# Casting the last stage's weights to bf16 in DRAM during the first stage

## What was changed

Six DRAM tensors are added, bf16 copies of the gate columns of w_in, of w_branch_a, w_branch_b, w_out, w_ff1 and w_ff2. Stage 1 fills them with 64 casting DMAs from DRAM to DRAM, issued on GpSimd's queue behind stage 1's own weight loads. They have a semaphore group of their own ("bg"), which the barriers ahead of stages 2 to 4 leave out and the one ahead of stage 5 takes in. Stage 5 loads its weights from the copies, without a cast, on SyncE's queue.

```diff
-                     for q in ("sp", "pool", "act")}
+                     for q in ("sp", "pool", "act", "bg")}
+        self.include_bg = False
...
-            barrier = self.barrier_vals
+            barrier = [(sm, v) for (sm, v, grp) in self.barrier_vals if grp != "bg" or self.include_bg]
...
-            stage1(nc, P, NT, x_loc, w_in, norm1_g, proj, projT, ident)
+            stage1(nc, P, NT, x_loc, w_in, norm1_g, proj, projT, ident,
+                   precast=([(wg_bf, w_in[:, NRES:DPROJ], D), (pa_bf, w_pa, 512), (pb_bf, w_pb, 512), (wo_bf, w_out, D),
+                             (ff1_bf, w_ff1, D), (ff2_bf, w_ff2, 4 * D)] if "s5" in stages else []))
...
+            P.include_bg = True
+            stage5(nc, P, NT, x_loc, ya, yb, wg_bf, norm1_g, norm2_g, pa_bf, pb_bf, wo_bf, ff1_bf, ff2_bf, out, ident)
...
             P.dma("pool", W[:, k, :], w_in[k * 128:(k + 1) * 128, 0:NRES], writes=[("W", k)])
         P.dma("sp", g1T[:], norm1_g.rearrange("(c p) -> p c", p=128), writes=["g1T"])
+        for (dst, src, rows) in precast:
+            for r in range(0, rows, 128):
+                P.dma("pool", dst[r:r + 128, :], src[r:r + 128, :], writes=[("precast", id(dst), r)], semgrp="bg")
...
-            P.dma("pool", Wg[:, k, :], w_in[k * 128:(k + 1) * 128, NRES:DPROJ], writes=[("Wg", k)])
-            P.dma("pool", Wo[:, k, :], w_out[k * 128:(k + 1) * 128, :], writes=[("Wo", k)])
+            P.dma("sp", Wg[:, k, :], w_in[k * 128:(k + 1) * 128, :], writes=[("Wg", k)])
+            P.dma("sp", Wo[:, k, :], w_out[k * 128:(k + 1) * 128, :], writes=[("Wo", k)])
         for k in range(4):
-            P.dma("pool", PA[:, k, :], w_pa[k * 128:(k + 1) * 128, :], writes=[("PA", k)])
-            P.dma("pool", PB[:, k, :], w_pb[k * 128:(k + 1) * 128, :], writes=[("PB", k)])
+            P.dma("sp", PA[:, k, :], w_pa[k * 128:(k + 1) * 128, :], writes=[("PA", k)])
+            P.dma("sp", PB[:, k, :], w_pb[k * 128:(k + 1) * 128, :], writes=[("PB", k)])
...
-                P.dma("pool", W1c[wq][:], w_ff1[:, fc * 512:(fc + 1) * 512].rearrange("(k p) n -> p k n", p=128), writes=[("W1c", wq)])
-                P.dma("pool", W2c[wq][:], w_ff2[fc * 512:(fc + 1) * 512, :].rearrange("(k p) n -> p k n", p=128), writes=[("W2c", wq)])
+                P.dma("sp", W1c[wq][:], w_ff1[:, fc * 512:(fc + 1) * 512].rearrange("(k p) n -> p k n", p=128), writes=[("W1c", wq)])
+                P.dma("sp", W2c[wq][:], w_ff2[fc * 512:(fc + 1) * 512, :].rearrange("(k p) n -> p k n", p=128), writes=[("W2c", wq)])
```

More of the change, by code:

```diff
@@ L38, in __init__, with op @@
         self.stage_first = True
-    def op(self, eng, fn, reads=(), writes=(), dma=False):
+    def op(self, eng, fn, reads=(), writes=(), dma=False, semgrp=None):
         deps = set()
@@ L55, in op @@
             deps = {d for d in deps if self.ops[d]["eng"] != "pe" or self.ops[d]["dma"]}
-        self.ops.append(dict(eng=eng, fn=fn, deps=deps, dma=dma, flag=dma))
+        self.ops.append(dict(eng=eng, fn=fn, deps=deps, dma=dma, flag=dma, semgrp=(semgrp or eng)))
         for k in reads:
@@ L62, in op, with dma @@
         return i
-    def dma(self, q, out, in_, reads=(), writes=()):
-        return self.op(q, lambda e: e.dma_start(out=out, in_=in_), reads, writes, dma=True)
+    def dma(self, q, out, in_, reads=(), writes=(), semgrp=None):
+        return self.op(q, lambda e: e.dma_start(out=out, in_=in_), reads, writes, dma=True, semgrp=semgrp)
     def flush(self):
@@ L81, in flush @@
             if o["dma"]:
[L82 to L86, removed]
+                sg_ = o["semgrp"]
+                s = self.drr[sg_] % self.NDS
+                self.drr[sg_] += 1
+                pre_wait[i] = (self.dsem[sg_][s], self.dtot[sg_][s])
+                self.dtot[sg_][s] += 16
+                comp[i] = (self.dsem[sg_][s], self.dtot[sg_][s], 16)
             elif o["flag"]:
@@ L132, in flush @@
             block.gpsimd(lambda e: emit("pool", e))
-        bv = [(self.sem[e], self.cnt[e]) for e in self.CE]
+        bv = [(self.sem[e], self.cnt[e], e) for e in self.CE]
         for q in self.dsem:
             for s in range(self.NDS):
-                bv.append((self.dsem[q][s], self.dtot[q][s]))
+                bv.append((self.dsem[q][s], self.dtot[q][s], q))
         self.barrier_vals = bv
@@ L205, in build_program @@
     fzB_in = din("c_fzB", [128, 256])
+    ff1_bf = dscr("ff1_bf", [D, 4 * D], BF16)
+    ff2_bf = dscr("ff2_bf", [4 * D, D], BF16)
+    wg_bf = dscr("wg_bf", [D, 2048], BF16)
+    wo_bf = dscr("wo_bf", [D, D], BF16)
+    pa_bf = dscr("pa_bf", [512, D], BF16)
+    pb_bf = dscr("pb_bf", [512, D], BF16)
     kc_scr = dscr("kc_scr", [2, 65, CT * 128], BF16)
@@ L227, in build_program @@
         if "s5" in stages:
-            stage5(nc, P, NT, x_loc, ya, yb, w_in, norm1_g, norm2_g, w_pa, w_pb, w_out, w_ff1, w_ff2, out, ident)
+            P.include_bg = True
+            stage5(nc, P, NT, x_loc, ya, yb, wg_bf, norm1_g, norm2_g, pa_bf, pb_bf, wo_bf, ff1_bf, ff2_bf, out, ident)
         P.final = True
@@ L231, in build_program, with stage1 @@
     return nc
-def stage1(nc, P, NT, x_loc, w_in, norm1_g, proj, projT, ident):
+def stage1(nc, P, NT, x_loc, w_in, norm1_g, proj, projT, ident, precast=()):
     NB = NT // 4
```

## What the kernel has to compute

```python
h = rms_norm(x, norm1_g)
proj = h @ w_in                      # 1024 x 5408; the last 2048 columns are the merge gates
y_a = nsa_mixer(...)                 # compressed, selected and window attention, 512 wide
y_b = mlstm_mixer(...)               # matrix memory with a causal convolution, 512 wide
gate_a, gate_b = split(sigmoid(mgate), 2)
mixed = gate_a * (y_a @ w_branch_a) + gate_b * (y_b @ w_branch_b)
x = x + mixed @ w_out
h2 = rms_norm(x, norm2_g)
x = x + square(relu(h2 @ w_ff1)) @ w_ff2      # 1024 x 4096 and 4096 x 1024
```

## The kernel as it stood

| what | value |
|---|---|
| time, median of 2 runs | 8016.78 us (7960.49 to 8073.07) |
| time of the profiled execution | 7973.02 us |
| its span, slowest core (5) | 7971.5 us |
| spans of the eight cores | 7908.3 to 7971.5 us |
| mean granted TensorE clock, core 5 | 0.808 |
| busy: PE, DVE, ACT | 5108.2 us (64%), 2714.3 us (34%), 2909.2 us (36%) |
| DMA, software queue | 158.20 MB, 13.5% of the 16 engines' span |
| DMA, hardware queue | 188604 packets, 283.61 MB, 12.9% |

### Profiler output for the unedited kernel

One profiled execution on the slowest core, in us unless ns is written; L12 is line 12 of the kernel. 1 busy time (PEld: TensorE's weight loads), 2 busy tenths in 40 slices (PEclk: granted clock), 3 DMA queues, 4 the chain that ended last, 5 costly groups with the idle time before them and its releaser, 6 DMA issues.

```text
span 7971.5 us, 86375 instructions; the slowest of 8 cores (7908.3 to 7971.5 us)
## 1 busy us (share of the span) xinstructions
PE 5108.2 (64%) x24076; PEld 2316.2 (29%) x24076; DVE 2714.3 (34%) x5816; ACT 2909.2 (36%) x5405; POOL 194.8 (2%) x325
## 2 busy tenths in 40 slices
PE   5777752121215736677777777777786777877778
PEld 2333322121211112223333333333332333333333
DVE  1222215555552144333222222212113444434444
ACT  1212213232321023445555555666673222222212
POOL 0000000000000010000000000000001000000000
PEclk9888876666665556788889989999898889988889
DMA  5444442212121110000000000000006466444564
GB/s 125 118 111 113 118 109 47 54 41 59 41 59 20 17 44 27 20 24 16 24 16 14 11 16 16 8 16 8 16 1 105 87 111 111 69 80 81 105 111 74
DMA packets 304344, 447.33 MB, mean 56 GB/s; under 512 B 68426, under 2 KB 159884, under 8 KB 303500
## 3 DMA queue, kind: packets, MB, share of 16 engines
q0 software_dynamic: 115280, 158.20, 13.5%
q1 hardware_dynamic: 188604, 283.61, 12.9%
HBM read 481.09 MB, written 118.84 MB: 75 GB/s over the span
## 4 chain that ended last, share of the span: by engine, by line
PE 55%; DVE 17%; DMA 10%; ACT 9%; issue 8%; DVEq 1%; SPq 0%; ACTq 0%; POOL 0%; POOLq 0%
PE s_psc L937 7%; PE s_psc L935 7%; PE s_povT L947 7%; PE s_pq L656 6%; PE s_pq L665 5%; PE s_pp L303 5%; PE s_pp L321 4%; DVE s_acc L404 4%; DMA s_qkT<-projT 3%; PE s_ph L736 3%; DMA s_xt<-x_loc 2%; ACT s_PT L943 2%; PE s_pq L619 2%; PE s_pq L642 1%; PE s_pq L622 1%
## 5 line engine op out<-in xcount | busy, mean ns | idle before, releaser
L943 ACT ACTIVATE s_PT<-s_psc 128x512 bf16<-128x512 f32 x2424 | 1375.5, 595 | 374.4 <-PE s_psc L937 320.1
L947 PE MATMUL s_povT<-s_PT,s_Vs 128*65 128x512 bf16 x2112 | 875.9, 419 | 245.5 <-ACT s_PT L943 244.6
L935 PE MATMUL s_psc<-s_QT,s_KsT 65*128 65x512 bf16 x2112 | 892.4, 424 | 127.4 <-ACT s_PTc L977 127.4
L937 PE MATMUL s_psc<-s_mnegT,s_onehot 128*128 128x512 bf16 x2072 | 869.5, 420 | 0.0
L464 PE MATMUL s_pk<-ident,s_kpT 128*128 128x128 bf16 x256 | 27.6, 237 | 913.9 <-DVE s_kpT L459 913.9
L665 PE MATMUL s_pq<-s_W2c,s_aT 128*128 128x512 bf16 x2048 | 452.3, 379 | 104.6 <-DVE s_aT L659 104.6
L656 PE MATMUL s_pq<-s_hT,s_W1c 128*128 128x512 bf16 x2048 | 469.3, 389 | 12.9 <-DVE s_hT L594 12.9
L951 DVE TENSOR_SCALAR s_rcM<-s_pov 128x4 f32<-128x4 f32 x128 | 20.7, 162 | 1324.0 <-PE s_pov L1085 1316.3
L658 ACT ACTIVATE s_rl<-s_pq 128x512 f32<-128x512 f32 x256 | 152.9, 597 | 833.5 <-PE s_pq L656 833.5
L947 PEld LDWEIGHTS s_povT<-s_PT,s_Vs 128*65 128x65 bf16 x2112 | 254.2, 120 | 692.8 <-issue 528.2
L666 DVE TENSOR_TENSOR s_xk<-s_pq,s_xk 128x512 f32<-128x512 f32 x512 | 353.6, 691 | 159.8 <-PE s_pq L665 158.6
(11 more groups left out here) (235 smaller groups left out, 7174.1 us busy)
## 6 DMA issues: line engine op xcount, KB each, us to landing
s_W1c<-w_ff POOLq DMA_DIRECT2D x64, 1024.0 KB, 10.6
s_W2c<-w_ff POOLq DMA_DIRECT2D x64, 1024.0 KB, 9.3
proj<-s_stg SPq DMA_DIRECT2D x192, 256.0 KB, 2.1
s_qkT<-projT SPq DMA_DIRECT2D x16, 2060.0 KB, 14.9
s_xt<-x_loc SPq DMA_DIRECT2D x64, 512.0 KB, 3.2
projT<-s_stgT SPq DMA_DIRECT2D x128, 256.0 KB, 2.6
s_mv<-proj SPq DMA_DIRECT2D x16, 1024.0 KB, 17.0
s_kvt<-proj SPq DMA_DIRECT2D x64, 256.0 KB, 2.8
```

Source lines behind the costliest of these rows:

```text
L935: P.op("pe", lambda e: e.matmul(pscb[:, :], lhsT=ksrc, rhs=QTg, start=True, stop=(len(extra) == 0)), reads=kkeys + [qtkey], writes=[("psc" ...
L937: P.op("pe", lambda e, l_=l_, r_=r_, xi=xi: e.matmul(pscb[:, :], lhsT=l_, rhs=r_, start=False, stop=(xi == len(extra) - 1)), reads=k_, wri ...
L943: P.op("act", lambda e: e.activation(out=PT[pi_][:], in_=psc[pq][:, :], func=AF.Exp), reads=[("psc", pq)], writes=[("PT", pi_)])
L947: P.op("pe", lambda e: e.matmul(acc[0:65, :], lhsT=vsrc, rhs=PT[pi_][:], start=first, stop=last), reads=[("PT", pi_)] + vkeys, writes=[acc ...
```

## Timing with the edit

The edit cost 2.1% of the run time.

The changed kernel takes 8165.95 us (median of 11 runs, lowest 8084.02), the kernel before 7999.48 us (median of 10, lowest 7951.48). The ratio is 1.0209, with a 95% interval of 1.0156 to 1.0263: slower, clear of the noise, though the interval leaves open whether by more than 2%. On some executions the cores of one die run at a lower granted clock and take longer; the ratio leaves them out, and this is why the medians lie above the profiled executions. The profiled execution took 8106.69 us against 7973.02 us.

What follows compares the result with a forecast made beforehand. Bound where the change acts: stage 5's block boundaries and first weights, not steady weight loads. Plus 100 us in stage 1, minus 80 at the boundaries, gave plus 20 on about 7,970: 7,990 us, range 7,890 to 8,100.

Steps and rivals of the forecast that it cites:

- a loss of 100 us in stage 1: Stage 1, x loads and projection stores exposed to the casts: 24 MiB of bf16 written from 48 MiB read, plus 100 us.
- a gain of 80 us at the block boundaries of stage 5: Seven boundaries of stage 5: refill issued behind stores and x loads, about 7 us each instead of 18, minus 80 us.
- with twelve in the queue I expect stage 1 to run at about 40% of its pace for those 171 us: First quarter of stage 1: twelve casting loads queued slow it to about 40% of its pace for 171 us, plus 100 us.
- The length of the burst: Casts in stage 1: 25.2 MB at the software queue's 147 GB/s takes about 171 us of all DMA engines.
- its strongest rival: DRAM-to-DRAM stores nearly stop stage 1 for 300 us, boundaries gain nothing: 8,250 us; slower by over 2% given 0.10.
- the feed-forward weights were no limit: Feed-forward part of stage 5: steady weight loads don't bound it; TensorE idles 12.9 us in all before 2,048 matmuls.
- The start of stage 5: First weights hold the chain 34 + 25 us; they land sooner, but the first x tile queues behind them: counted 0.

## Looking back

### Why the prediction was wrong

The forecast was 7,990 us (7,890 to 8,100), no change that counts; the kernel took 8,166 us, with a ratio of 1.0209 to before (1.0156 to 1.0263). The forecast was the sum of a loss of 100 us in stage 1 and a gain of 80 us at the block boundaries of stage 5. The profiles show +191 us and -48 us. Both places and both mechanisms were named rightly; both terms were mis-sized, in the same direction, and the loss, 91 us short, weighed most.

- **The main cause of the slowdown** is that all 64 casts, 24 MiB written, are let go in one pile behind stage 1's own weight load. They kept the 16 DMA engines full from 60 to 296 us; in that time stage 1 got its packets through at 13% of its pace (1,615 hardware-queue packets from 100 to 280 us, 12,413 before), it issued 20 stores of projections from 60 to 300 us instead of 80, TensorE waited for the staging tiles of these stores, and it ended 191 us late. With the casts alone, stage 5 as before, it ended 193 us late. With the same bytes in the same packets, four casts a block, it ended 39 us late and the kernel took 7,937 us (the middle of three executions at that clock 7,932 us), under the 7,959 us of the best run of before on that chip.
- **The step that failed: "with twelve in the queue I expect stage 1 to run at about 40% of its pace for those 171 us".** The pace measured is 13%. The 40% was a guess; the rows ahead of the prediction had only one point, the first x tile behind eight casting loads, 43.5 us against 3.2 us, which is 7%, and pointed lower. In the changed kernel the engines served the two queues packet for packet (367 and 368 from 130 to 200 us), and a casting packet, up to 32,768 bytes long, took 1.66 us in the mean where the other took 0.06.
- **The length of the burst** was taken from the rate of casting loads into SBUF, 147 GB/s over their whole busy time. From DRAM to DRAM the casts wrote 23.97 MB in 236 us, 102 GB/s: 236 us, not 171. The forecast's own sum, 87% of 236 us lost, gives 205 us, and 191 were measured; with the pace alone put right it gives 149 us, with the length alone 142, so the two errors count about alike. The prediction had named stores from DRAM to DRAM that run slower and nearly stop stage 1 as its strongest rival, and held it unlikely; for the first stage this is in kind what happened.
- **The gain at the boundaries** of stage 5, seven times the storing of one block and the first x load of the next, was counted as 18 us down to 7 each, 80 us in all. On core 3 they went from 17.5 to 10.7 us in the mean, 48 us in all. What was put at nothing is a wait that both kernels have: the x load stands behind four stores in SyncE's queue, and the fourth waits for the block's last addition, 5.2 us behind the first. To that come the x loads, 4.0 to 6.2 us, not 3.2.
- **What held:** the feed-forward weights were no limit (12.9 us of waiting before and after). With their refill off the boundaries the x loads got faster, from 8.7 to 10.0 us before to 4.0 to 6.2 us. The start of stage 5 gained nothing: on core 3 the first product with w_branch_b began 66 us after the first weight load before and 68 us after it now, as the first x tile queued behind the weights (issued 21 us after the first of them, 0.5 us before the change).
- **Long packets are not the whole cause.** Cutting the casting packets to 1 KB, so that each turn is short, brought back only 25 us of 191: a store of projections then landed in 17.9 us (2.1 before the change), but the engines stayed full for 310 us. What helped was leaving the engines gaps: one cast in flight at a time, 101 us late; that and short packets, 84 us; the long packets in four piles of sixteen casts, one pile a block, 123 us; in sixteen piles of four, 39 us.

What stays open: why a store of 128 packets takes 17.9 us among 1 KB casting packets of about 0.1 to 0.2 us each, with two casting packets served for each of the hardware queue's (15,018 and 7,559). Whether it waits in its own queue, on single slow engines or on memory isn't separated by these runs. Nor is it known why sixteen piles cost 39 us in one profile and 12 in another.

### What to carry to other kernels

A transfer in the background is not free because the engines are half idle on average. Price it where it runs: how long does it keep them full without a break, and which DMAs of the stage stand in the chain of waits then? Release it in portions tied to the stage's own progress, each shorter than what the stage's buffers can put off, and only then look at packet sizes. When the contention around a load goes, ask what else stands ahead of it: here the x load sits behind four stores in its queue, and the wait for the last store's data, 5.2 us, was hidden before and is now half of what a boundary costs.

### What the runs showed of the hardware

- While SyncE was itself held up in its issues (130 to 200 us of the changed kernel, core 3), the engines served 367 packets of the casting queue and 368 of the other, though the first were up to 32,768 bytes long. With casting packets of 1 KB the counts were 15,018 and 7,559 in 180 us, so one for one is shown for the long packets only.
- A casting packet from DRAM to DRAM could write 16 or 32 KB in one turn of 2.4 or 4.8 us: eight rows of 2 KB or four of 8 KB that lie side by side in source and copy.
- A DMA that SyncE issued into full engines held SyncE itself: 3.5 us in the median and up to 28.2 us for the issue of a projection store, against 0.3 us before.
- Casts that wrote to DRAM were slower for each byte than those to SBUF: 23.97 MB in 91.8% of 236 us (core 3, 60 to 296 us), 111 GB/s of busy engines, against 6.91 MB in 73.2% of the first 60 us of the kernel before (core 3), 157 GB/s. The packets differ in length too (6,720 bytes for the loads of the first 60 us). Changed kernel, the casting queue:

```profile
q0 software_dynamic: 2751, 23.97, 91.8%
```

- The loss may depend on the other cores as well: the spread casts cost 39 us with all cores at a granted clock of 0.806 to 0.811, and 12 us by the median on a die whose neighbour was at 0.781 to 0.793. That is two profiles of one kernel on two chips, a hint and no more.
